# A two-block transformer kernel: the last expert choice and its gathers as one stage, with value gathers by half tiles

**Trace summary.** How to read it: one execution, slowest core, us unless ns; L and a number is a source line. 1 busy time by engine, 2 the same in 40 slices (tenths; PEclk the granted TensorE clock), 3 DMA queues, 4 the chain that set the end, 5 groups by cost and what they waited for, 6 DMA issues and landing times. The chain is left out here.

```text
span 5505.8 us, 90406 instructions
## 1 busy us (share of the span) xinstructions
PE 3757.9 (68%) x37234; PEld 2839.5 (52%) x37234; DVE 2580.3 (47%) x5992; ACT 1035.8 (19%) x2682; POOL 1709.0 (31%) x1745
## 2 busy tenths in 40 slices
PE   7988896976666595765645599887500255778788
PEld 6777674864444362653421188776400011566677
DVE  3755647675554354784460023664788500133310
ACT  1233311222222011332210022341100000112310
POOL 0000003245555344455567500000077776100000
PEclk9999998987777797776767799999755577888999
DMA  5422246777777587677689843002399999422233
GB/s 208 133 101 102 86 139 256 259 236 233 249 244 246 196 323 275 228 241 243 233 305 364 321 133 112 3 3 81 103 382 348 369 365 363 173 81 60 88 118 119
DMA packets 298920, 1117.86 MB, mean 203 GB/s; under 512 B 33681, under 2 KB 39073, under 8 KB 289953
## 3 DMA queue, kind: packets, MB, share of 16 engines
q0 software_dynamic: 221184, 805.40, 41.0%
q1 hardware_dynamic: 77344, 306.90, 16.7%
HBM read 1111.13 MB, written 1.05 MB: 202 GB/s over the span
## 5 line engine op out<-in xcount | busy, mean ns | idle before, releaser
L2051 POOL DMA_INDIRECT ring<-in_peer_u,expert_number x620 | 720.7, 1162 | 1938.7 <-DVE expert_number L2349 1247.1
L2009 DVE CUSTOM_DVE_ANT_0 ring<-ring,tok 128x1024 f32<-128x1024 f32 x620 | 747.5, 1222 | 184.1 <-DMA ring<-in_peer_u,expert_number 160.3
L2034 PE MATMUL psum<-spare,picked 128*32 128x512 f32 x1728 | 339.9, 845 | 460.3 <-DMA spare<-in_peer_v,expert_turned 385.9
L2065 POOL DMA_INDIRECT spare<-in_peer_v,expert_turned x432 | 410.3, 950 | 187.5 <-issue 106.7
L2034 PEld LDWEIGHTS psum<-spare,picked 128*32 128x32 f32 x1728 | 74.3, 134 | 722.4 <-issue 721.6
L176 PE MATMUL psum<-h,weight_ring 128*128 128x256 f32 x1728 | 385.5, 387 | 22.6 <-PEq L95 22.6
L176 PEld LDWEIGHTS psum<-h,weight_ring 128*128 128x128 f32 x1728 | 335.9, 195 | 71.6 <-issue 23.9
L2200 DVE SCALAR_TENSOR_TENSOR x_tokens<-psum,gate,x_tokens 128x128 f32<-128x128 f32 x32 | 8.6, 342 | 631.5 <-PE psum L2189 631.5
L1758 PE MATMUL psum<-h,weight_ring 128*128 128x256 f32 x1344 | 294.2, 380 | 3.9 <-PEq L95 3.9
L1758 PEld LDWEIGHTS psum<-h,weight_ring 128*128 128x128 f32 x1344 | 254.7, 190 | 42.1 <-issue 7.9
L1315 PE MATMUL psum<-h,weight_ring 128*128 128x256 f32 x1056 | 236.4, 386 | 8.7 <-PEq L95 8.7
(11 more groups left out here) (582 smaller groups left out, 7359.4 us busy)
## 6 DMA issues: line engine op xcount, KB each, us to landing
weight_ring<-in_w_in SPq DMA_DIRECT2D x226, 512.0 KB
ring<-in_ada_w SPq DMA_DIRECT2D x24, 1024.0 KB, 11.6
weight_ring<-in_w_q SPq DMA_DIRECT2D x48, 512.0 KB
weight_ring<-in_ada_w SPq DMA_DIRECT2D x16, 1024.0 KB, 6.3
weight_ring<-in_w_out SPq DMA_DIRECT2D x32, 512.0 KB
gate_ring<-in_w_gate SPq DMA_DIRECT2D x32, 512.0 KB, 3.7
weight_ring<-in_w_mlp_in SPq DMA_DIRECT2D x32, 512.0 KB
weight_ring<-in_w_mlp_out SPq DMA_DIRECT2D x8, 2048.0 KB
```

The costliest lines, as they stand in the source:

```text
L2009: dve.tensor_tensor_reduce(place.rows, place.rows, b.tok[:, tile, :], 1.0, 0.0, ALU.mult, ALU.add, b.dots[:, tile, slot:slot + 1]).then_in ...
L2034: mm = pe.matmul(out, place.window.columns[:, strip, STRIP - 1 - c:2 * STRIP - 1 - c], part.rows[:, 512 * half:512 * half + 512], start=(c ...
L2051: pool.indirect_dma_start(place.rows, None, b.tables["u"], bass.IndirectOffsetOnAxis(ap=b.number[:, r:r + 1], axis=0)).then_inc(place.sem, 16)
L2065: pool.indirect_dma_start(part.rows, None, b.tables["v"], bass.IndirectOffsetOnAxis(ap=job.lists.turned[:, token:token + 1], axis=0)).then ...
```

**Timings so far.**

| | before |
|---|---|
| median of 3 runs | 5526.73 us (5525.85 to 5529.13) |
| profiled execution, its own time | 5507.76 us |
| span of the profiled execution | 5505.8 us |
| TensorE busy (share of the span) | 3757.9 us (68%) |
| VectorE busy | 2580.3 us (47%) |
| ScalarE busy | 1035.8 us (19%) |
| GpSimd busy | 1709.0 us (31%) |
| DMA packets' time on the software queue, share of 16 engines | 41.0%, 805.40 MB |
| DMA packets' time on the hardware queue | 16.7%, 306.90 MB |
| mean granted TensorE clock, share of full speed | 0.829 |

**Computes.**

```python
def block(hc):
    ...
    s1, i1 = lax.top_k(s[:, :, 0], PEER_TOPK)
    s2, i2 = lax.top_k(s[:, :, 1], PEER_TOPK)
    ...
    best, pos = lax.top_k(cand, PEER_TOPK)
    ...
    u = jnp.take(p['peer_u'], eidx, axis=0)
    ...
    v = jnp.take(p['peer_v'], eidx, axis=0)
    ...
```

**Change tried.** The last choice has a function of its own, `choose_last`, in which scores, sorts, gathers, dot products and value matmuls are one stage. GpSimd gathers the 32 slots of a head pair of the first tile once that pair is sorted; VectorE uses 16 of the first 64 rows in groups of four in and after the second pair's sort, the other 48 ahead of the third pair's. The `v` gathers go by groups of 64 slots of one tile: one gather brings 64 choices of two tokens, and the weights' window has two columns for it, each masked to one half of the partitions. So four groups of 16 batches take the place of two tiles of 32. The 64 `v` gathers of the first group are issued after its rows; then the other 64 slots of the first tile; then rows of the second tile alternate with batches, four to four. Queries, normed tokens and keys lie in what later are row buffers; the weight ring serves as four of the 16 `v` buffers, so the next stage's weights are fetched when the last batch is consumed. The two earlier jobs use the new grouping too, in the old stages: weights are made, and `v` gathers open, for every 64 rows used and no longer for every 128.

```diff
-def sort_heads(k, dve, s, pair):
+def sort_heads(k, dve, s, pair, between=None):
...
+        if between is not None:
+            between()
...
+HALF, PAIRS, GROUPS = SLOTS // 2, BATCHES // 2, 4
+def batch_of(m):
+    group, c = divmod(m, PAIRS)
+    return group // 2, group, c
+def turn_half(k, pe, out, values):
+    for q in range(2):
+        mm = pe.matmul(out[64 * q:64 * q + 64, :], values, k.ident[:, q:P:2], start=True, stop=True)
+    return mm
...
-        return BATCHES * min(self.weighed, self.finished + 1 if self.banks[0] == self.banks[1] else 2)
+        return PAIRS * min(self.weighed, 2 * (self.finished + 1) if self.banks[0] == self.banks[1] else GROUPS)
...
+                mm = pe.matmul(out, place.window.columns[:, strip, STRIP - 1 - 2 * c:2 * STRIP - 1 - 2 * c], part.rows[:, 512 * half:512 * half + 512],
+                               start=(m % BATCHES == 0), stop=(m % BATCHES == BATCHES - 1), skip_group_check=True)
...
-    token = SLOTS * tile + STRIP * strip + c
-    pool.indirect_dma_start(part.rows, None, b.tables["v"], bass.IndirectOffsetOnAxis(ap=job.lists.turned[:, token:token + 1], axis=0)
+    pair = HALF * group + PAIRS * strip + c
+    pool.indirect_dma_start(part.rows, None, b.tables["v"], bass.IndirectOffsetOnAxis(ap=job.lists.turned[:, pair:pair + 1], axis=0)
...
-    tokens = slice(SLOTS * tile + c, SLOTS * tile + SLOTS, STRIP)
-    pool.tensor_copy(place.window.columns[:, :, STRIP - 1], job.lists.weights[:, tokens]).then_inc(k.picked.sem, 1)
+    if job.weights_kept[group] is not None:
+        pool.wait_ge(*job.weights_kept[group])
+    pairs = slice(HALF * group + c, HALF * group + HALF, PAIRS)
+    shape = [P, STRIPS, 2]
+    pool.tensor_tensor(place.window.columns[:, :, STRIP - 1:STRIP + 1], job.lists.weights[:, pairs].unsqueeze(2).broadcast_to(shape),
+                       k.halves.unsqueeze(1).broadcast_to(shape), ALU.mult).then_inc(k.picked.sem, 1)
...
-    if job.weighed < 2 and job.row >= SLOTS * (job.weighed + 1):
-        weigh_tile(k, job)
+    if job.row // HALF > job.weighed:
+        weigh_rows(k, job)
...
+    b, first, last = job.shared, HALF * job.weighed, HALF * (job.row // HALF)
+    dots, gw = (t[:].rearrange("p t c -> p (t c)")[:, first:last] for t in (b.dots, b.gw))
...
+def choose_last(k, l, dram, x, mod, job, then):
...
+    job.banks = [6, 4]
...
+        lent = buffers(k, mem, spare=[16, 1024], picked=[6, STRIPS, 2 * STRIP - 1])
+        flat = lent.spare[:].rearrange("p n c -> p (n c)")
+        q, h, keys = (flat[:, 1024 * a:1024 * z].rearrange("p (n t) -> p n t", t=t) for a, z, t in ((0, 4, 256), (4, 6, 256), (6, 8, P)))
+        channel_norm(k, x, h, 8, 1024, 1e-6, mod.scale2, mod.shift2)
...
+        extra = spare_rows(k, 8, *(lent.spare[:, j, :] for j in range(16)))
+        own, windows, marks = b.slots, k.windows, {}
+        b.slots, job.turn = [*own, *extra[8:12]], 0
+        k.spare_slots, k.own_slots, k.windows = [*extra[12:16], *extra[0:8], *b.weight_ring], True, [Window(lent.picked[:, n]) for n in range(6)]
...
+            landed = [t.count for t in wl]
+            for slot in extra[0:8]:
+                slot.leave(k.scored.sem, k.scored.at(16), 0)
+            for slot in b.weight_ring:
+                slot.leave(mu.sem, mu.at(16), 0)
...
+                    if n in (5, 7):
+                        t = (n - 5) // 2
+                        if t:
+                            pe.wait_ge(k.tokens_kept.sem, k.tokens_kept.at(1))
+                        for j in range(8):
+                            mm = pe.transpose(k.psum[:, 3072 + j * P:3072 + j * P + P], h[:, j, P * t:P * t + P], k.ident)
+                        mm.then_inc(k.turned.up(), 1)
+                score(15)
...
+            def numbered(dve, pair):
+                chain, part, hs = chained(k, dve), slice(32 * pair, 32 * pair + 32), slice(2 * pair, 2 * pair + 2)
+                for t in range(2):
+                    dve.scalar_tensor_tensor(s.expert[:, t, part].rearrange("p (h j) -> p h j", j=16), by_tile[1][:, t, hs], float(KEYS), by_tile[2][:, t, hs],
+                                             ALU.mult, ALU.add).then_inc(vec.up(), 1)
+                marks["expert", pair] = vec.count
+                dve.wait_ge(vec.sem, vec.count)
+                chain(dve.tensor_scalar(b.number[:].rearrange("p (t c) -> p t c", t=2)[:, :, part], s.expert[:, :, part], first, None, ALU.add))
+                marks["chosen", pair] = vec.count
+            def shifted(dve, half):
...
+            RAISED, TURNED, GELU = (17, 20), (3, 5), (18, 21, 23, 25)
+            @block.vector
+            def _(dve):
+                chain = chained(k, dve)
+                chain(dve.tensor_copy(lists.gate[:], mod.gate2))
+                sort_heads(k, dve, s, 0)
+                numbered(dve, 0)
+                dve.wait_ge(k.tokens_kept.sem, k.tokens_kept.at(2))
+                sort_heads(k, dve, s, 1, lambda: use_rows(k, dve, 4))
+                numbered(dve, 1)
+                shifted(dve, 0)
+                use_rows(k, dve, 4)
+                shared_out(dve, 0)
+                use_rows(k, dve, 4)
+                numbers_turned(dve, 0)
+                used_up(dve, 0)
+                sort_heads(k, dve, s, 2, lambda: ("weighted", 0) in marks or weighted(dve, 0))
+                numbered(dve, 2)
+                sort_heads(k, dve, s, 3)
+                numbered(dve, 3)
+                shifted(dve, 1)
+                numbers_turned(dve, 1)
+                shared_out(dve, 1)
+                for group in range(1, GROUPS):
+                    used_up(dve, group)
+                    use_rows(k, dve, 4)
+                    weighted(dve, group)
...
+                def turn_weights(group):
+                    pe.wait_ge(vec.sem, marks["weighted", group])
+                    if group >= 2:
+                        pe.wait_ge(*job.weights_kept[group - 2])
+                    turn_half(k, pe, k.bank(2 + group % 2, HALF), dots[:, group_of[group]]).then_inc(k.turned.up(), 1)
+                    job.weighed = group + 1
+                pe.wait_ge(k.tokens_kept.sem, k.tokens_kept.at(2))
+                turn_numbers(0)
+                turn_weights(0)
+                use_batches(k, pe, 12)
+                turn_numbers(1)
+                use_batches(k, pe, 4)
+                for group in range(1, GROUPS):
+                    turn_weights(group)
+                    use_batches(k, pe, PAIRS)
+            @block.gpsimd
+            def _(pool):
+                waiting = []
+                def gather_batch(m):
+                    for strip in range(STRIPS):
+                        gather_part(k, pool, m, strip)
+                    waiting.append(m)
+                    if len(waiting) > 2:
+                        pick_weights(k, pool, waiting.pop(0))
+                def gather_chosen(pair, first_row):
+                    pool.wait_ge(vec.sem, marks["chosen", pair])
+                    for r in range(first_row, first_row + 32):
+                        gather_row(k, pool, r)
+                pool.memset(lent.picked[:], 0.0).then_inc(k.pool_step.up(), 1)
+                gather_chosen(0, 0)
+                gather_chosen(1, 32)
+                pool.wait_ge(k.pool_step.sem, k.pool_step.count)
+                pool.wait_ge(vec.sem, marks["turned", 0])
+                for m in range(PAIRS):
+                    gather_batch(m)
+                gather_chosen(2, 64)
+                gather_chosen(3, 96)
+                pool.wait_ge(vec.sem, marks["turned", 1])
+                for group in (2, 3):
+                    rows = iter(range(HALF * group, HALF * group + HALF))
+                    for n in range(PAIRS):
+                        for r in itertools.islice(rows, 4 if n else 12):
+                            gather_row(k, pool, r)
+                        gather_batch(PAIRS * (group - 1) + n)
+                for m in range(3 * PAIRS, 4 * PAIRS):
+                    gather_batch(m)
+                while waiting:
+                    pick_weights(k, pool, waiting.pop(0))
+            @block.sync
...
+                sp.wait_ge(k.batch_used.sem, job.consumed[4 * PAIRS - 1])
+                for slot in range(SLOTS_W):
+                    fetch(k, sp, then, slot, k.ring)
+                    wl[slot].up(16)
...
-                    choose_experts(k, l, dram, x[:], mx, last_choice, weight(dram.w_in_2, 8))
-                    finish_experts(k, last_choice)
+                    choose_last(k, l, dram, x[:], mx, last_choice, weight(dram.w_in_2, 8))
```

More of the change, by code:

```diff
@@ L1 @@
+import itertools
 import math
@@ L64, in __init__ @@
         self.picked = self.counter("weights_picked")
+        self.tokens_kept = self.counter("tokens_kept")
         self.gathered = [self.counter(f"row_gathered{j}") for j in range(28)]
@@ L1943, in __init__ @@
         self.batch, self.batches_fetched, self.groups = 0, 0, {}
-        self.weighed, self.finished, self.consumed, self.weights_kept = 0, 0, {}, {0: None, 1: None}
```

(74 more changed lines are left out.)

117 lines of the change are left out of this document (added).

**Estimate beforehand.** The prediction took the DMA engines to bound the last stage after its serial sorts. With 52 us gained there, the earlier jobs nearly even and extra weighing stages costing a few us, it forecast 5476 us, range 5428 to 5525.

**Outcome.** The kernel needs nearly the same time, 0.46% more.

| | before | after |
|---|---|---|
| median of 20 runs each | 5516.9 us | 5545.07 us |
| ratio to before, 95% interval | | 1.0046 [1.0033, 1.0059] |
| span of the profiled execution | 5505.8 us | 5528.9 us |

A forecast was written before the change was run, and what follows sets the result against it.

The forecast's parts named there:

- The last stage: Last choice and its gathers: first rows go out 69 us earlier, ending near 4668 in place of 4720, 52 us gained.
- the next stage's weights, fetched at the end: End of the last choice: the weights' fetch moved there hides behind the closing stages; no size given.
- The earlier jobs: Two earlier expert jobs: values open at 64 rows, mixer slower, later tail shorter, the two taken as nearly even.
- The extra weighing stages: Added weight making in the earlier jobs: claimed to cost a few us.
- The strongest way to the other side: Two earlier jobs: mixers 65 us slower, tails 25 shorter each; 80 us cost against 52 gained, near 5555; slower 0.09.

**Why the prediction was wrong.**

The forecast was 5476 us, and faster by over 0.2% with a chance of 0.86; measured were 5545 us and a slowdown of 0.46%. The main cause: the change lets the value batches of the two earlier expert jobs open at 64 used rows, and the mixers that host those jobs take only 20 or 19 rows a unit in place of 27 while values are open. With that cut removed and nothing else, the changed kernel took 5440.85 us, a ratio to the kernel before of 0.9864 where the change has 1.0046. With the cut kept and values opened at 128 rows again it had 0.9931, and with both edits 0.9882. So the earlier opening costs 0.0115 with the cut, and without it nothing that these runs can tell.

**The last stage: right.** The prediction had the first gather 69 us earlier, some of it lost in the second sort, and 52 us kept. In the traces the first gather is 69.7 us earlier from the stage's start (39.9 us against 109.6), the last batch 49.8 us, the last multiply-add 47.4 us. Put back to the old last stages, the kernel with the new grouping had a ratio of 1.0136 where the change has 1.0046, so the new stage is worth 50 us. What was lost in between is seen in the DMA share, 0.73 in the 37 us after the first gather and 0.89 in the next 54 us, against 0.97 later. That the next stage's weights, fetched at the end, hide behind the closing stages also held: from the last multiply-add to the end of the span are 777.9 us after and 778.2 us before.

**The earlier jobs: this step failed.** The prediction said that mixers with open values go slower, that the later tail gets shorter, and took "the two as nearly even". It rested this on 51 gathers issued in 100 us with values open, against 45 without. Six of the 51 instructions on GpSimd's row are copies of weights (2700 to 2800 us of the kernel before, 21 row gathers, 24 value gathers, 6 copies), so it is 45 against 45. A unit of 27 rows in 60 us and one of 39 gathers (19 rows, five batches of four) in 86 us have that same pace. So a mixer that is slowed by open values moves gathers no faster while it lasts. As an estimate from these figures and the tail's 1.45 us a gather, worked out below: the extra 26 us of a unit carry 12 gathers, which the tail would move in 17 us. At 51 in 100 us it would have been 17 gathers and 25 us, nearly even.

The traces give the sum for the main tokens' job. The mixer is counted from the end of the context's job, and the tail runs from the mixer's end to this job's closing multiply-adds:

| | mixer | rows and batches left | tail | together |
|---|---|---|---|---|
| before | 698 us | 40 and 44 | 316 us | 1014 us |
| after | 761 us | 52 and 34 | 274 us | 1035 us |
| after, rows in full | 766 us | 8 and 34 | 209 us | 974 us |

A batch is four gathers. So 216 gathers were left before, 188 after and 144 with full rows; the tail moves one in about 1.45 us (209 us / 144, 274 / 188, 316 / 216). The change paid 63 us of mixer time and took only 28 gathers out of the tail: 40 value gathers fewer, but 12 row gathers more; the tail got 42 us shorter. With full rows nearly the same mixer time (766 us) takes out 72, worth 107 us. So the mechanism of "a slower mixer and a shorter tail" was right, and its balance depends on the rows. With full rows a long unit carries 47 gathers in about 88 us, 20 more than a short one for some 28 us more; at 1.45 us each they are worth 29 us. By this estimate opening early is even there, as the two kernels with full rows measured (0.9864 and 0.9882).

The context's job has no tail of its own, and it loses more. The second choice starts 60.0 us later (2037.1 us against 1977.1), and only 16.5 us come back in the choice itself, which has 19 batches to finish and not 22. That is 43.5 us lost, the main tokens' job loses 21 us, and 6.4 us more come in the stages between it and the last choice, for which no run gives a reason.

Of the 60 us, 46.4 are there at the end of the mixer's last unit (1846.7 us against 1800.3). The other 13.6 us come in the stages from there to the choice, which take 190.4 us; it was 176.8 us before. In them the timeline of the changed kernel shows the last row gathers issued behind a value batch, VectorE without work for 68.51 us until the first of these rows lands, and TensorE idle for 28.67 us until the weights are turned:

```profile
1956.83 0.97 POOL L2083 DMA_INDIRECT more<-in_peer_v,expert_turned  x1 [8.86 <-PE psum L2052]
...
1961.83 0.94 POOL L2069 DMA_INDIRECT ring<-in_peer_u,expert_number  x1 [0.31 <-issue]
...
1967.82 1.22 DVE L2027 CUSTOM_DVE_ANT_0 ring<-ring,tok 128x1024 f32<-128x1024 f32 x1 [68.51 <-DMA ring<-in_peer_u,expert_number]
...
1985.21 0.48 PE L1923 MATMUL psum<-constants,dots 128*64 128x64 f32 x4 [28.67 <-DVE dots L2179]
```

The kernel before has no such wait for weights, but its TensorE waits 38.6 us for value gathers in these stages, so what the stall costs on balance is not shown. With full rows all rows of that job are used in its seventh unit, the stages take 158.8 us, and the second choice starts 27.8 us sooner than in the changed kernel (2009.3 us), although the mixer ends 4 us later.

**The extra weighing stages: small, as said.** They were put at "a few us". With weights made at every 64 rows but values opened late, the kernel had a ratio of 0.9946, against 0.9931 without the extra stages: 8 us by the ratios, which their intervals do not tell from nothing, and 16.5 us by the two traces, for four stages.

**The strongest way to the other side** named in the prediction, mixers 65 us slower and tails only 25 us shorter in each job, was close in its total, with other terms. The main tokens' mixer became 63 us longer and its tail 42 us shorter; the context's job 60 us longer up to the second choice and that choice 16.5 us shorter. Its time of 5555 us is 10 us over the measured one. The chance of 0.09 for slower was far too small for a mechanism with a term of some 60 us a job, which had been set equal to the shorter tails and not summed.

My theory during the experiments was wrong once more: I held the hosting of value batches to be the cost, and the number of rows in a unit to move the time by less than 20 us. It moved it by 100.

**What to carry to other kernels.**

When background work rides in the pieces of another stage, count what a piece carries in each mode and not only how long it takes: a longer piece with less on board can lose more than the tail gives back. Count it by operation, since an engine's row also holds the small instructions that come with the work. A change that switches a mode earlier also switches on whatever other code does in that mode, so search for every reader of the condition (here `values_open`), in functions that the diff leaves alone too. And when a change touches a shared helper, sum its effect for every user; the stage that the change was named for gained its 50 us, and two users ahead of it lost 75.

**What the runs showed of the hardware that was not expected.**

In a mixer unit that hosts five value batches, eight more dot products of 1.22 us each, with as many gathers of 512 KB, added only 1.3 us to a unit of some 86 us in the main tokens' job (six long units in 527 us against 519). In the context's job seven more added about 6 us. The waits of such a unit in the changed kernel (engine, line, releaser: total us, times, longest) show engines waiting in turn for TensorE, and TensorE for them, while VectorE (busy 40.53 us of 86) and the DMA engines (share 0.69) have room:

```profile
DVE TT L685 <- PE psum L721: 23.1, 4, 21.4
ACT E L702 <- PE psum L721: 20.9, 10, 13.7
POOL ring L2069 <- DVE dots L2027: 17.2, 6, 7.6
...
PE psum L1105 <- DVE S L1074: 7.6, 1, 7.6
```

The duration of a gather on GpSimd's row is not that of the transfer. The first gather of the last choice in the kernel before is 0.97 us long at 3976.50 us, and the dot product that waits for its data starts at 3981.09 us, 4.6 us after the issue. The Trainium skill, Perfetto Trace Analysis, section DMA Instruction — SWDGE (GPSIMD), says that the profiler's end of such an instruction is the end of the descriptors' generation and not of the data's movement; this trace agrees. So the pace of gathers is read from the DMA share and from the uses, and that pace (about 1.45 us each over a stretch bound by them) is what the sums above go by.
